# Memory keys and values projected in half units between the steps of the gated linear attention

**Profile.** The page is one execution under the profiler, slowest core; times in us unless marked ns, Lnnn a source line. Parts: engine busy times, 40 slices in busy tenths (PEclk is TensorE's granted clock), DMA queues, the critical chain, the costliest instruction groups (busy, mean ns, idle before and its releaser), DMA issues.

```text
span 2581.3 us, 37222 instructions
## 1 busy us (share of the span) xinstructions
PE 2426.8 (94%) x15244; PEld 1504.9 (58%) x15244; DVE 1393.5 (54%) x2515; ACT 1045.3 (40%) x1336; POOL 831.1 (32%) x509
## 2 busy tenths in 40 slices
PE   6996768999999897999999999999999999999999
PEld 3442446664694675777777777677754444444444
DVE  5234264536434599665858575210016767776774
ACT  5445522225314223445656565644422323332332
POOL 3323111112103212333232323233346565566500
PEclk9997766789869998999999999999999999999999
DMA  4422225421412202333655565663357878888863
GB/s 157 130 75 98 82 62 208 158 102 66 165 64 68 98 1 79 129 133 133 191 166 178 166 192 181 202 221 133 133 198 303 328 297 327 321 334 319 323 232 146
DMA packets 200555, 445.13 MB, mean 172 GB/s; under 512 B 18417, under 2 KB 83970, under 8 KB 192194
## 3 DMA queue, kind: packets, MB, share of 16 engines
q1 hardware_dynamic: 168562, 326.26, 36.7%
q0 software_dynamic: 31824, 116.48, 12.4%
HBM read 358.40 MB, written 84.02 MB: 171 GB/s over the span
## 4 chain that ended last, share of the span: by engine, by line
PE 62%; DMA 16%; DVE 11%; ACT 5%; issue 3%; SPq 1%; POOL 1%; DVEq 0%; ACTq 0%
PE banks L722 26%; PE banks L372 14%; DMA arena<-g_dram 9%; PE banks L762 9%; DMA arena<-u_t 6%; PE banks L696 2%; PE banks L570 2%; PE banks L663 2%; DVE arena L1691 2%; DVE arena L1709 1%; ACT arena L1239 1%; DVE arena L1695 1%; DVE arena L1698 1%; ACT arena L1228 1%; SPq L818 1%
## 5 line engine op out<-in xcount | busy, mean ns | idle before, releaser
L722 PE MATMUL banks<-arena 128*128 128x320 f16 x6144 | 842.0, 300 | 16.0 <-issue 13.7
L722 PEld LDWEIGHTS banks<-arena 128*128 128x128 f16 x6144 | 599.9, 98 | 248.3 <-issue 16.7
L762 PE MATMUL banks<-arena 128*128 128x512 f16 x3072 | 665.6, 380 | 7.5 <-DVE arena L1698 6.7
L762 PEld LDWEIGHTS banks<-arena 128*128 128x128 f16 x3072 | 300.4, 98 | 372.6 <-DVE arena L1698 9.1
L976 POOL TENSOR_TENSOR arena<-arena 128x1024 f16<-128x1024 f32 x128 | 287.6, 2248 | 671.0 <-ACT arena L1231 671.0
L372 PE MATMUL banks<-arena 128*128 128x512 f16 x1632 | 366.8, 388 | 18.6 <-POOL arena L872 11.8
L872 POOL TENSOR_TENSOR arena<-arena 128x2048 f16<-128x2048 f32 x40 | 163.2, 4085 | 424.1 <-ACT arena L1009 423.9
L372 PEld LDWEIGHTS banks<-arena 128*128 128x128 f16 x1632 | 162.1, 100 | 219.0 <-issue 23.5
L1691 DVE TENSOR_TENSOR arena<-arena 128x512 f32<-128x512 f32 x128 | 88.2, 689 | 344.5 <-DMA arena<-g_dram 344.5
L1247 ACT ACTIVATE arena<-arena 128x1024 f16<-128x1024 f32 x128 | 134.7, 1053 | 306.4 <-DMA arena<-v_t 221.8
L970 POOL DMA_INDIRECT arena<-v_t,arena x128 | 168.2, 1314 | 170.5 <-DVE arena L1709 142.0
(11 more groups left out here) (211 smaller groups left out, 2313.9 us busy)
## 6 DMA issues: line engine op xcount, KB each, us to landing
arena<-u_t SPq DMA_DIRECT2D x128, 512.0 KB, 4.0
arena<-v_t SPq DMA_DIRECT2D x128, 512.0 KB, 8.0
g_dram<-arena SPq DMA_DIRECT2D x128, 320.0 KB, 2.4
w_dram<-arena SPq DMA_DIRECT2D x16, 2048.0 KB, 10.0
arena<-w_dram SPq DMA_DIRECT2D x32, 1024.0 KB, 5.2
arena<-g_dram SPq DMA_DIRECT2D x128, 256.0 KB, 9.1
arena<-w_in SPq DMA_DIRECT2D x12, 1024.0 KB, 5.2
arena<-bias_p POOLq DMA_DIRECT2D x32, 256.0 KB, 3.2
```

The lines of the kernel that those rows point to most:

```text
L722: mm = pe.matmul(PS[:, 2 * (n % 2) + i, 0:320], u16[:, n % RING, a, kk, :], b[:, kk, 320 * i:320 * i + 320], start=(kk == 0 and x == 0), s ...
L762: mm = pe.matmul(PS[:, g, :], a16[:, m % YRING, a, t * P:(t + 1) * P], v16[:, m % YRING, b, half * 512:(half + 1) * 512], start=(m == 0 an ...
```

**Timings so far.**

- median of three runs: 2584.77 us (2580.36 to 2588.53)
- span of the profiled execution: 2581.3 us
- TensorE busy: 2426.8 us, 94%
- VectorE busy: 1393.5 us, 54%
- ScalarE busy: 1045.3 us, 40%
- GpSimd busy: 831.1 us, 32%

**Reference program.**

```python
z = rmsnorm(x, g_mix) @ w_in        # q, k, v of group A; q, k, v of GLA; gate input gl; swish gate r
log_a = log_sigmoid(gl @ w_gate2 + b_gate2) / 16

def step(state, inp):               # GLA, in blocks along the rows
    ...
    att = jnp.einsum('bqhk,bshk,bqshk->bhqs', qb, kb, decay)
    o_intra = jnp.einsum('bhqs,bshv->bqhv', att, vb)
    state = jnp.exp(last)[..., None] * state + jnp.einsum('bshk,bshv->bhkv', k_dec, vb)
    return state, o_inter + o_intra

def mem_kv(mem, g_mem, w_ck, w_cv, g_ck):
    m = rmsnorm(mem, g_mem)
    k = rmsnorm((m @ w_ck).reshape(b, n, X_HEADS, X_HEAD_DIM), g_ck)
    v = (m @ w_cv).reshape(b, n, X_HEADS, X_HEAD_DIM)
    return k, v                     # both are outputs too; used by the cross-attention
```

**Modification.**

- The memory rows are loaded behind unit 2 to a place of their own, and the memory norm (ScalarE, VectorE) and its transposes are placed among the input projections, behind unit 2 on TensorE.
- Units 6 to 9 all use `w16[0]`. A half is refilled once TensorE has used that half of the unit before (`mem_half`, or the unit's end).
- `mem_part(u, h)` does half of the contraction for both memory tiles; the two results stay open in their banks between the halves. Unit 6 lies around the gates, units 7 to 9 lie in GLA tiles 0 to 2: the first half behind the `A` matmuls, the second behind `KV`.
- The norm of the keys is cut into `key_square`, `key_sum`, `key_root` and `key_norm`, placed between steps of GLA; value copies lie in tiles 1 and 2, key transposes and their copies in tile 3.

```diff
         hT = halves(TA, T)
-        memT = halves(TA, NMEM)
-        mk_tm = at(TA + 2048, 2, D)
+        mem_x = at(MM, 2, D)
+        memT = halves(MM + 2048, NMEM)
+        mk_tm = at(TA, 2, D)
         glT = AR[0:17, TA + 4096:TA + 4096 + T]
...
         keys_sb = at(TM + 4096, 2, NK)
+        mk_sq = [AR[:, TM + 512:TM + 1024], AR[:, TM + 1536:TM + 2048]]
         ST = TM + 5424
...
         sm_max = at(ST + 64, SM, 2)
+        mk_ss = at(ST + 72, 2, 2)
+        mk_rs = at(ST + 76, 2, 2)
         S_p = at(TM + 6020, 2, P)
...
         wgl_s = sem("gate_weights_split")
+        mem_half = sem("mem_half_projected")
         og_hi = sem("gla_out_high")
...
+        def wslot(u):
+            return 0 if 6 <= u <= 9 else u % 2
+
...
         NORMS = {"mix": (0, NT, lambda t: X[:, t, :], hT),
-                 "mem": (1, 2, lambda t: mk_tm[:, t, :], memT),
+                 "mem": (1, 2, lambda t: mem_x[:, t, :], memT),
                  "cross": (2, NT, lambda t: X[:, t, :], hT),
...
                     for a, b in PASSES:
-                        mm = pe.matmul(ps, rows[:, a, k, t * P:(t + 1) * P], w16[u % 2][:, b, k, :],
+                        mm = pe.matmul(ps, rows[:, a, k, t * P:(t + 1) * P], w16[wslot(u)][:, b, k, :],
                                        start=(k == 0 and a + b == 0), stop=(k == KT - 1 and a == 1))
...
                     project(u, hT, "z", t)
+                if u == 2:
+                    norm_transposes("mem", 0, 1)
             pe.wait_ge(wgl_s, 1)
...
                 mm.then_inc(done, 1)
-            norm_transposes("mem", 0, 1)
-            for u in range(6, 10):
+            mem_banks = {}
+
+            def mem_part(u, h):
+                pe.wait_ge(w_split, 2 * u + h + 1)
                 for t in range(2):
-                    if u == 6:
+                    if u == 6 and h == 0:
                         for g in range(2):
                             drained(pe, "Tmem", t, g)
-                    project(u, memT, "m", t)
-            for t in range(2):
+                    if h == 0:
+                        mem_banks[t] = open_group(pe, ("m", u, t))
+                    ps, done = mem_banks[t]
+                    for k in range(4 * h, 4 * h + 4):
+                        for a, b in PASSES:
+                            mm = pe.matmul(ps, memT[:, a, k, t * P:(t + 1) * P], w16[wslot(u)][:, b, k, :],
+                                           start=(k == 0 and a + b == 0), stop=(k == KT - 1 and a == 1))
+                    if h == 1:
+                        mm.then_inc(done, 1)
+                if h == 0:
+                    mm.then_inc(mem_half, 1)
+                unit_last[u] = ("m", u, 1)
+
+            def mem_keys():
                 pe.wait_ge(hn["mk"][3], 4)
-                for g in range(2):
-                    ps, done = open_group(pe, ("mkT", t, g))
-                    for j in range(4):
-                        mm = pe.transpose(ps[:, j * P:(j + 1) * P], mk_tm[:, t, (4 * g + j) * P:(4 * g + j + 1) * P],
-                                          ident)
-                    mm.then_inc(done, 1)
+                for t in range(2):
+                    for g in range(2):
+                        ps, done = open_group(pe, ("mkT", t, g))
+                        for j in range(4):
+                            mm = pe.transpose(ps[:, j * P:(j + 1) * P],
+                                              mk_tm[:, t, (4 * g + j) * P:(4 * g + j + 1) * P], ident)
+                        mm.then_inc(done, 1)
...
+            mem_part(6, 0)
             drained(pe, "gl", 0)
...
                 gla_gate(t)
+            mem_part(6, 1)
             for t in range(NT):
...
                     mm.then_inc(done, 1)
+                if t < 3:
+                    mem_part(7 + t, 0)
                 drained(pe, "kh", t)
...
                         mm.then_inc(done, 1)
+                if t < 3:
+                    mem_part(7 + t, 1)
                 drained(pe, "A", t, 0)
...
                     gla_decay(t + 1)
+                if t == 3:
+                    mem_keys()
                 gla_tile(t)
...
                             for a, b in PASSES:
-                                mm = pe.matmul(ps[:, 0:320], w16[u % 2][:, a, k, j * P:(j + 1) * P],
+                                mm = pe.matmul(ps[:, 0:320], w16[wslot(u)][:, a, k, j * P:(j + 1) * P],
                                                h16[:, b, k, 320 * i:320 * i + 320],
...
                 unit(u)
-                if u == 7:
+                if u == 2:
                     for b in range(2):
-                        if b == 0:
-                            full(sp, "gl", 1)
-                        sp.dma_start(mk_tm[:, b, :], mem_in[b * P:(b + 1) * P, :]).then_inc(mem_in_s[b], 16)
+                        sp.dma_start(mem_x[:, b, :], mem_in[b * P:(b + 1) * P, :]).then_inc(mem_in_s[b], 16)
...
                     pool.wait_ge(w_hi, 2 * u + h + 1)
-                    w = w16[u % 2][:, :, 4 * h:4 * h + 4, :].rearrange("p x k n -> p x (k n)")
+                    w = w16[wslot(u)][:, :, 4 * h:4 * h + 4, :].rearrange("p x k n -> p x (k n)")
                     pool.tensor_tensor(w[:, 1], raw[:, h].rearrange("p k n -> p (k n)"), w[:, 0], ALU.subtract)\
...
                 act.wait_ge(w_in_s[h], 16 * (u + 1))
-                if h == 0 and u >= 2:
-                    full(act, *unit_last[u - 2])
-                link(act, act.activation(w16[u % 2][:, 0, 4 * h:4 * h + 4, :], raw[:, h], ACT.Copy, scale=USCALE), act_step)
+                if 7 <= u <= 10:
+                    if h == 0:
+                        act.wait_ge(mem_half, u - 6)
+                    else:
+                        full(act, "m", u - 1, 1)
+                elif h == 0 and u >= 2:
+                    full(act, *unit_last[5 if u == 11 else u - 2])
+                link(act, act.activation(w16[wslot(u)][:, 0, 4 * h:4 * h + 4, :], raw[:, h], ACT.Copy, scale=USCALE), act_step)
                 act.activation(raw[:, h], raw[:, h], ACT.Copy, scale=USCALE).then_inc(w_hi, 1)
...
             head_norm("qk", [(("z", u, t), (q_tm, k_tm)[u][:, t, :], lambda u=u, t=t: ahead(u, t)) for u in range(2) for t in range(NT)], 8, 64)
+            norm_stats("mem", lambda t: act.wait_ge(mem_in_s[t], 16))
             for u, dst in ((2, v_tm), (3, qk_tm), (4, vg)):
...
                 copy_out(glT[0:16, 320 * i:320 * i + 320], "gl", i, scale=1.0 / USCALE)
-            norm_stats("mem", lambda t: act.wait_ge(mem_in_s[t], 16))
-            def mk_free(u, t):
-                ahead(u, t)
-                act.wait_ge(nrm["mem"][1], 2)
-            head_norm("mk", [(("m", u, t), mk_tm[:, t, (u - 6) * 512:(u - 5) * 512], lambda u=u, t=t: mk_free(u, t))
-                             for u in range(6, 8) for t in range(2)], 2, 256)
-            for u in range(8, 10):
-                for t in range(2):
-                    ahead(u, t)
-                    copy_out(mv_tm[:, t, (u - 8) * 512:(u - 7) * 512], "m", u, t, scale=1.0 / USCALE)
-            for t in range(2):
-                for g in range(2):
-                    copy_out(mkT[:, 4 * g:4 * g + 4, t * P:(t + 1) * P], "mkT", t, g)
-
-            act.wait_ge(outs["mk"], 16)
+            def key_square(i):
+                u, t = 6 + i // 2, i % 2
+                dst = mk_tm[:, t, (u - 6) * 512:(u - 5) * 512]
+                copy_out(dst, "m", u, t, scale=1.0 / USCALE)
+                drained(act, "m", u, t)
+                act.activation(mk_sq[i % 2], dst, ACT.Square).then_inc(hn["mk"][0], 1)
+
+            def key_root(i):
+                act.wait_ge(hn["mk"][1], i + 1)
+                act.activation(mk_rs[:, i % 2, :], mk_ss[:, i % 2, :], ACT.Sqrt, scale=1.0 / 256, bias=eps_sb)\
+                   .then_inc(hn["mk"][2], 1)
+
             for t in range(NT):
...
             act.activation(ll, ll, ACT.Ln, bias=1.0).then_inc(g_l, 1)
+            key_square(0)
+            key_square(1)
+            split_half(7, 0)
...
                     copy_out(dst[:, :, t * P:(t + 1) * P], which + "T", t)
+            split_half(7, 1)
...
                     decays(t + 1)
+                if t == 3:
+                    for b in range(2):
+                        for g in range(2):
+                            copy_out(mkT[:, 4 * g:4 * g + 4, b * P:(b + 1) * P], "mkT", b, g)
                 copy_out(kh_tm[:, t % 2, :], "kh", t)
+                if t < 3:
+                    split_half(8 + t, 0)
...
                    .then_inc(rstd, 1)
+                if t < 2:
+                    key_root(2 * t)
+                    key_root(2 * t + 1)
                 if t == 0:
                     act.wait_ge(kout_s, 16)
+                    key_square(2)
+                    key_square(3)
                 if t:
                     out_high(t - 1)
+                if t in (1, 2):
+                    for b in range(2):
+                        copy_out(mv_tm[:, b, (t - 1) * 512:t * 512], "m", 7 + t, b, scale=1.0 / USCALE)
```

(37 more changed lines are left out.)

**Forecast.** The prediction took the serial memory stage and the attention tiles' chain through all engines as the bound: tile 0's output 48 us earlier, less 24 us of tile growth, leaves 24 us, so 2,560 us, between 2,545 and 2,573.

**After the run.** The edit saved 1.5% of the run time.

The changed kernel took 2552.36 us, median of 4 runs (2546.51 to 2561.52), beside 2586.65 us for the kernel before (2580.36 to 2590.80): 0.9852 of its time, 95% interval 0.9822 to 0.9883, about 38 us (1.48% of 2586.65); the two medians differ by 34.3 us. The profiled executions spanned 2581.3 us before and 2553.2 us after.

What follows compares the result with a forecast made beforehand.

Steps and rivals of the forecast that it cites:

- TensorE had room in the tiles: Attention tiles before the change: TensorE busy only 27.9 of 40 us, at a granted clock of 0.62, leaving room for matmuls.
- the gates would begin near 199 us: Start of the attention's gates on TensorE, before at 274.7 us: near 199 us with half a memory unit ahead.
- the norm's transposes: Memory norm's transposes, moved among the input projections where TensorE is full: 4 us put back on the chain.
- The half unit ahead of them: Half a memory unit on TensorE ahead of the gates: 6.5 us put back on the chain.
- the output of tile 0 would then come 48 us earlier: Tile 0's output, before at 303.4 us, comes near 251 us: 52 us earlier, less the transposes 48.
- ScalarE's added work: Between gates and tile 0's output: two half splits and two squared keys on ScalarE add 10 us.
- TensorE's 13 us in tile 0: Tile 0 of the attention: TensorE's added work lengthens the path to the output by 13 us.
- tiles 1 to 3 would lose 24 us: Attention tiles 1, 2 and 3 grow by 10, 9 and 5 us, giving back 24 of the 48 us.
- The reason given for tiles 1 and 2: After an output: copies 5 us, split 3.8, GpSimd 4.1, second half 6.5, output about 5: 24 to 25 us.
- the halves of a tile might not overlap at all: Each half pays split, subtraction and matmuls in turn, 29 us a tile; three tiles lose 87 us; slower overall given 0.04.
- everything behind merely moves earlier: Work behind the attention's tiles only starts earlier, with no further gain or loss counted.
- norm and waits: Memory stage before the change: of 82 us about 52 are four units; the rest is memory norm and weight-split waits.

**Why the prediction's direction and time held, and which term was off.**

The forecast was 2,560 us, 2,545 to 2,573, from 2584.77 us. The changed kernel took 2552.36 us, inside the range, but the gain was undersized: 25 us forecast, 34 us by the medians and about 38 by the ratio (30 to 46 by its interval).

The main cause is overlap. Before, the four memory units were a stage on the chain between the gate projection and the gates, 82 us long with their norm and the waits for their weights. Now three of them run between the steps of the gated linear attention, where TensorE waited for the other engines. With only the norm moved early the kernel took 0.9952 of its time before (12 us); with everything but the norm's move it took 0.9889 (29 us); with both 0.9852 (38 us). So the larger part of the gain, about 29 us, is the half units between other work, and the norm is worth about 12.

Point by point:

- That TensorE had room in the tiles: right. Tiles 1 and 2 took in 96 memory matmuls, 24.9 us of TensorE, and grew by 8.0 and 6.5 us. With 44 of its 48 left out, tile 1 was only 1.7 us shorter.
- That the gates would begin near 199 us, before 4 us for the norm's transposes, so near 203 with them: they began at 199.31. The half unit ahead of them took 5.3 us, not 6.5, and the transposes cost less, as the next point says.
- That the output of tile 0 would then come 48 us earlier, 52 less 4 for the transposes: this is the term that was mis-sized. It came 60.3 us earlier (303.37 to 243.03). Forecast from gates to output was 28.6 us and 23 more; measured were 43.7 us in all, 15.1 more. With the half unit above, three things made the difference of 12.3 us:
  - ScalarE's added work cost 8.4 us (forecast 10): from the gates to tile 0's first matmul 26.8 us in place of 18.4. The exponential behind the gates no longer needed a table load of 1.28 us: the square roots of the memory norm and the key norm, which had changed the table, were gone from there.
  - TensorE's 13 us in tile 0 cost 6.7. The two halves took 11.6 us. The output's matmuls took 3.1 us in place of 5.4, at a granted clock of 1.00 in place of 0.50. And TensorE's wait of 1.8 us for VectorE's state was filled.
  - The transposes moved the end of the gate projection only from 192.76 to 194.10 us, 1.3 us, and not 4. Among the projections they took 1.9 us, at a granted clock of 1.00, where behind the gate projection they had taken 3.67 at 0.50.
- That tiles 1 to 3 would lose 24 us: near, 21.5 (8.0, 6.5 and 7.0 where 10, 9 and 5 were forecast), but by luck. The reason given for tiles 1 and 2, that the second half waits for its split and subtraction, failed: the second half began 0.6 us behind the start of the state's products in all three tiles, waiting for no split. By the trace tile 1 is 4.8 us of ScalarE (the copy of the output, its norm and the key copies), and then 17.7 us of TensorE's own row of matmuls, 13.0 of them the two halves. With most of the memory matmuls left out, a path through ScalarE's queue, at the lower clock, was only 1.7 us shorter.
- That the halves of a tile might not overlap at all and the time end near 2,610 us: did not happen; the longest of the tiles with halves took 22.5 us.
- That everything behind merely moves earlier: so on the whole. In the profiled pair the softmax attention took 14 us longer after the change, 190.7 us at a granted clock of 0.62 in place of 176.7 at 0.70. In the changed kernel with the norm put back it took 176.7 us; with the norm early and ScalarE's splits of units 8 and 9 cut short, 174.5; with most memory matmuls left out as well, 198.7. The order there is the same in all of these: it is scatter of executions.

Rows on which the point on tile 0 rests, first before the change: the transposes, the table load, tile 0's first matmul, and the wait for the state.

```profile
200.17 3.67 PE L363 MATMUL banks<-arena 128*128 128x128 f32 x16 [7.41 <-DVE arena L1286]
...
279.86 1.28 ACT L1097 ACT_TABLE_LOAD   x1
...
293.13 0.69 PE L450 MATMUL banks<-arena 128*128 128x128 f32 x2 [3.00 <-DVEq L1384]
...
297.90 0.77 PE L489 MATMUL banks<-arena 128*128 128x128 f32 x2 [1.84 <-DVE arena L1353]
```

Then after it: the exponential, with no load ahead of it, and tile 0's first matmul.

```profile
203.91 0.42 ACT L1130 ACTIVATE arena<-arena 128x256 f32<-128x256 f32 x1
204.36 1.27 ACT L1131 ACTIVATE arena<-arena 128x1280 f32<-128x1280 f32 x1
...
226.11 0.69 PE L477 MATMUL banks<-arena 128*128 128x128 f32 x2 [6.84 <-DVEq L1449]
```

A stage that the prediction counted as "norm and waits" had one wait with a cause that was not seen. In the kernel before, VectorE's last subtraction ahead of the first memory unit took 4.55 us, and TensorE waited for it. VectorE's timeline, then GpSimd's, of the kernel before:

```profile
202.58 0.69 DVE L1299 TENSOR_TENSOR arena<-arena 128x512 f16<-128x512 f32 x1
...
204.36 4.55 DVE L1299 TENSOR_TENSOR arena<-arena 128x512 f16<-128x512 f32 x1
```

```profile
204.32 4.05 POOL L872 TENSOR_TENSOR arena<-arena 128x2048 f16<-128x2048 f32 x1 [28.47 <-ACT arena L1009]
```

The same operation of the same size took 0.69 us two microseconds before. The long one began 0.04 us after a subtraction of GpSimd began, and ended 0.54 us after that one ended. So the wait was some 3.9 us longer than with 0.69 us; with the norm moved early it went too.

**What to carry to other kernels.**

A stage in which one engine works while the others prepare for it can fit into a later chain in which that engine waits, and it cost there less than its busy time: 24.9 us of matmuls lengthened two tiles by 14.5 us, key copies and weight splits included. Before cutting the chain's own work, look for the next path and at the clock: with 44 of 48 memory matmuls left out, tile 1 was only 1.7 us shorter. And place GpSimd's long two-input operations where VectorE has nothing on the chain: with those matmuls left out, shorter operations on ScalarE moved GpSimd's subtractions onto the key norm and made the tile longer, from 20.8 to 26.1 us.

**What the runs showed of the hardware.**

VectorE operations with two operands in the arena, which lies in SBUF, were held up beside GpSimd's subtractions of arena operands, 4.07 us each: in a kernel with most memory matmuls left out and ScalarE's splits cut short, multiplications of 128x512 took 4.47 and 4.35 us beside them and 0.69 us with those cut to 16 columns, and the tile fell from 26.1 to 18.65 us. The Trainium skill's page "SBUF — State Buffer", section "Who interferes with whom", has a rule for it: a VectorE instruction with two SBUF inputs contends with a GpSimd instruction that reads SBUF, for a pair of ports that is an exclusive lock. The traces agree, with 4.47 us against 0.69. Operations with one large operand were not safe here either: with the splits cut short alone, four scalings of 128x128 on VectorE took 4.34 us beside a subtraction and 1.00 us in the next tile.

Filling TensorE raised its clock where it had worked lightly. Tile 1 ran at a mean granted clock of 0.85 with 48 memory matmuls and at 0.50 with 4. Its output's 24 small matmuls took 3.1 us at 1.00 (2.4 GHz) behind the memory matmuls, and 5.4 us at 0.50 (1.2 GHz) without most of them. Work put into the gaps thus pays for part of itself. The first half of units 7 to 9, behind a stretch of small matmuls and waits, took 6.25 to 7.65 us at mean clocks of 0.85 to 0.69; the second, right behind the first and the state's products, took 5.35 at 1.00.

The granted clock in the softmax attention differed between executions with the same order there, from 0.59 to 0.70, and the stage took from 198.7 to 174.5 us. It accounts for much of what single traces differ by at the end, so a milestone ahead of the stage, or several timed runs, was the better measure of the change.
